# Two transformer-like layers on one core: layers written out, other FFN chunks, and another order of work where the layers meet

### Which function is being tuned?

```python
def _rms_norm(x, w):
    y = x * lax.rsqrt(jnp.mean(x * x, axis=-1, keepdims=True) + NORM_EPS)
    return y * w

def _layer(x, mod, lp, ctx=None):
    sh1, sc1, g1, sh2, sc2, g2 = jnp.split(mod, N_MOD, axis=-1)
    h = _rms_norm(x, norm1_w) * (1.0 + sc1) + sh1
    proj = h @ w_in                       # then attention, retention, Fourier mixing
    ...
    x = x + g1 * mixed
    h2 = _rms_norm(x, norm2_w) * (1.0 + sc2) + sh2
    x = x + g2 * _conv_ffn(h2, w_up, conv_w, conv_b, w_down)
    return x

def _conv_ffn(h, w_up, conv_w, conv_b, w_down):
    u = h @ w_up
    u = up[:, :-2] * conv_w[0] + up[:, 1:-1] * conv_w[1] + up[:, 2:] * conv_w[2] + conv_b
    gate, val = jnp.split(u, 2, axis=-1)
    return (jax.nn.silu(gate) * val) @ w_down

for layer in range(2):
    xp, _ = _layer(xp, mod_ctx, lp)
    xs, _ = _layer(xs, mod_lat, lp, ctx=...)
# final RMS norm of both
```

### Which lines change?

The loop over the layers is written out in Python on all five engines, so counts in waits become constants and the conditionals vanish; the inner loops stay. The FFN chunks are 6, 8, 8. At the seam TensorE's first half of the next unit waits only for banks 0 and 2 (late residuals 0 and 1), and the wait for banks 1 and 3 stands before its second half. The half tiles 3 to 7 of the first half are made as tiles 0 to 2 were: VectorE multiplies by the spread rstd, ScalarE scales and shifts into `hf` and copies to `act_hi`, VectorE subtracts. That holds for both norms (`scaled_a`, `rest_a` and `lead_a` are shared); there they replace `scaled`, `rest` and `lead`, which had scale and shift on VectorE. TensorE makes the sums of the second half ahead of k == 4 instead of k == 3, and the spread of their result ahead of k == 7 instead of after the whole half. VectorE's and ScalarE's orders at the seam change.

```diff
-CHUNKS = (8, 8, 6)
+CHUNKS = (6, 8, 8)
-U_UP = (14, 26, 38)
-U_DOWN = (22, 34, 44)
+U_UP = (14, 24, 36)
+U_DOWN = (20, 32, 44)
...
-            with pe.Fori(0, DEPTH) as L:
+            for L in range(DEPTH):
...
-                with pe.If(L < 1):
+                if L < 1:
                     def first_half_in(k):
-                        if k == 3:
+                        if k == 4:
                             sums_half(0, "1", 1)
+                        if k == 7:
+                            spread_half(0, "1", 1)
                         pe.wait_ge(h2_ok, 16 + k + 1)
                         if k % 4 == 0:
                             split_wait(1, k // 4 + 1)
 
-                    pair_free(1, 0, 0)
-                    pair_free(1, 1, 0)
+                    for t in range(2):
+                        pair_free(0, t, U_DOWN[2] + 3)
                     half_jobs(0, [0, 1], 0, [0, 2], None, first_half_in)
-                    spread_half(0, "1", 1)
+                    for t in range(2):
+                        pair_free(1, t, 0)
                     half_jobs(0, [0, 1], 1, [1, 3], job_done, lambda k: pe.wait_ge(h2_ok, 16 + KD + k + 1))
...
                 def lead_a(k, shift=24, scale=scale2, base=32 * L):
                     if k >= 3:
-                        lead(k, PIECES[0], shift, tn2_ok, base, h2_hi_ok)
-                        return
+                        act.wait_ge(h2_ok, base + k - 2)
...
                     for k in range(3):
                         lead_a(k, 0, scale1, 16)
+                    squares_half(0, 1, 1, 8, 7)
+                    lead_a(3, 0, scale1, 16)
                     split_half(1, 0, 0)
-                    lead_a(3, 0, scale1, 16)
-                    squares_half(0, 1, 1, 8, 7)
+                    lead_a(4, 0, scale1, 16)
                     split_half(1, 0, 1)
-                    lead_a(4, 0, scale1, 16)
+                    lead_a(5, 0, scale1, 16)
                     squares_half(0, 1, 2, 8, 7)
-                    lead_a(5, 0, scale1, 16)
+                    squares_half(0, 1, 3, 8, 7)
                     lead_a(6, 0, scale1, 16)
-                    squares_half(0, 1, 3, 8, 7)
                     lead_a(7, 0, scale1, 16)
...
                     if k >= 3:
                         dve.wait_ge(h2_ok, base + k - 2)
-                        ins = scaled(k, PIECES[0], PC, scale)
-                    else:
-                        ins = dve.tensor_tensor(tn[:, k % 3, 0:TH], x[:, k, 0:TH], PC[:, 0:TH], ALU.mult)
+                    ins = dve.tensor_tensor(tn[:, k % 3, 0:TH], x[:, k, 0:TH], PC[:, 0:TH], ALU.mult)
...
                     dve.wait_ge(h2_hi_ok, base + k + 1)
-                    if k >= 3:
-                        rest(k, PIECES[0], shift).then_inc(h2_ok, 1)
-                    else:
-                        dve.tensor_tensor(act_lo[:, k, 0:TH], hf[:, k % 3, :], act_hi[:, k, 0:TH].bitcast(F32),
-                                          ALU.subtract).then_inc(h2_ok, 1)
+                    dve.tensor_tensor(act_lo[:, k, 0:TH], hf[:, k % 3, :], act_hi[:, k, 0:TH].bitcast(F32),
+                                      ALU.subtract).then_inc(h2_ok, 1)
...
                     scaled_1(4)
                     rest_1(2)
+                    add_half(0, 1, 1, 8)
                     split_half(1, 0, 0)
+                    scaled_1(5)
                     rest_1(3)
-                    add_half(0, 1, 1, 8)
                     residual_late(0, 2, 40, down)
+                    residual_late(0, 3, 40, down)
                     split_half(1, 0, 1)
-                    scaled_1(5)
+                    add_half(0, 1, 2, 8)
+                    add_half(0, 1, 3, 8)
                     rest_1(4)
-                    residual_late(0, 3, 40, down)
-                    add_half(0, 1, 2, 8)
                     scaled_1(6)
-                    add_half(0, 1, 3, 8)
                     rest_1(5)
+                    powers_half(0, "1", 1)
                     scaled_1(7)
                     rest_1(6)
                     rest_1(7)
-                    powers_half(0, "1", 1)
```

More of the change, by code:

```diff
@@ L483, in _ @@
                 first_weights(b)
-            with sp.Fori(0, DEPTH) as L:
+            for L in range(DEPTH):
                 unit_in(L, 1)
-                with sp.If(L < 1):
+                if L < 1:
                     sp.dma_start(const[:, CONST_A:NCONST], const_d[:, CONST_A:NCONST]).then_inc(const_in, 16)
@@ L1465, in _ @@
                 first_lead(k)
-            with act.Fori(0, DEPTH) as L:
+            for L in range(DEPTH):
                 chain.clear()
@@ L1763, in _ @@
                         square_units(down)
-                        with act.If(L < 1):
+                        if L < 1:
                             act.wait_ge(next_used, 2 * v + 2)
@@ L1922, in _ @@
                 first_rest(k)
-            with dve.Fori(0, DEPTH) as L:
+            for L in range(DEPTH):
                 chain.clear()
@@ L2331, in powers_half, with scaled_a @@
                          c_free if h == 0 else d_free)
-                def scaled_a(k, bc=NC * L + C_USE["bc2a"], scale=scale2, base=32 * L):
+                def scaled_a(k, bc=NC * L + C_USE["bc2a"], base=32 * L):
                     if k == 0:
@@ L2344, in scaled_a, with rest_a @@
                         ins.then_inc(tn2_ok, 1)
-                def rest_a(k, shift=24, base=32 * L):
+                def rest_a(k, base=32 * L):
                     dve.wait_ge(h2_hi_ok, base + k + 1)
-                    if k >= 3:
-                        rest(k, PIECES[0], shift).then_inc(h2_ok, 1)
-                    else:
-                        dve.tensor_tensor(act_lo[:, k, 0:TH], hf[:, k % 3, :], act_hi[:, k, 0:TH].bitcast(F32),
-                                          ALU.subtract).then_inc(h2_ok, 1)
+                    dve.tensor_tensor(act_lo[:, k, 0:TH], hf[:, k % 3, :], act_hi[:, k, 0:TH].bitcast(F32),
+                                      ALU.subtract).then_inc(h2_ok, 1)
                 def scaled_b(k, bc=ND * L + D_USE["bc2b"], scale=scale2, base=32 * L):
@@ L2458, in _ @@
                     if v < 2:
-                        with dve.If(L < 1):
+                        if L < 1:
                             dve.wait_ge(next_turned, v + 1)
@@ L2484, in _ @@
                 down = U_DOWN[2] + 2
-                with dve.If(L < 1):
+                if L < 1:
                     dve.sem_inc(h_ok, 1)
-                    bc, base = C_USE["bc1a"], 16
                     def scaled_1(k):
-                        scaled_a(k, C_USE["bc1a"], scale1, 16)
+                        scaled_a(k, C_USE["bc1a"], 16)
                     def rest_1(k):
-                        rest_a(k, 0, 16)
+                        rest_a(k, 16)
                     residual_late(0, 0, 40, down)
@@ L2580, in _ @@
             pool.tensor_tensor(rstd[:, 0:NT], vsum[:, 0:NT], half[:, 0:NT], ALU.pow).then_inc(first_rs, 1)
-            with pool.Fori(0, DEPTH) as L:
+            for L in range(DEPTH):
                 for name, n in RS_USE.items():
@@ L2608, in _ @@
                     if name == "n2b":
-                        with pool.If(L < 1):
+                        if L < 1:
                             for n in range(4):
```

### What does the profiler show before the change?

The page is one execution under the profiler, slowest core; times in us unless marked ns, Lnnn a source line. Parts: engine busy times, 40 slices in busy tenths (PEclk is TensorE's granted clock), DMA queues, the critical chain, the costliest instruction groups (busy, mean ns, idle before and its releaser), DMA issues.

```text
span 1763.4 us, 32465 instructions
## 1 busy us (share of the span) xinstructions
PE 1684.7 (96%) x11901; PEld 1534.0 (87%) x11901; DVE 966.1 (55%) x1474; ACT 583.4 (33%) x1047; POOL 165.0 (9%) x140
## 2 busy tenths in 40 slices
PE   6998999999999999999979999999999999999997
PEld 4887786499999999999968787846999999999997
DVE  3234547858663466346652354587676536543665
ACT  4413226515331233123242123453433213321332
POOL 2010005600000000000001000264000000000000
PEclk8999999999999999999989999999999999999999
DMA  9553501033323323312215444101222322222212
GB/s 324 177 179 123 184 31 55 1 102 104 88 84 111 115 71 105 106 53 65 79 59 167 161 148 159 55 1 54 72 72 72 96 72 65 78 72 72 72 64 81
DMA packets 174360, 169.78 MB, mean 96 GB/s; under 512 B 10382, under 2 KB 160996, under 8 KB 173344
## 3 DMA queue, kind: packets, MB, share of 16 engines
q1 hardware_dynamic: 171456, 159.55, 28.7%
q0 software_dynamic: 2784, 8.65, 1.4%
HBM read 159.78 MB, written 8.39 MB: 95 GB/s over the span
## 4 chain that ended last, share of the span: by engine, by line
PE 57%; issue 33%; DVE 5%; DMA 2%; SPq 1%; ACT 1%; POOL 0%; DVEq 0%; ACTq 0%; POOLq 0%
PE psum L562 56%; DMA m_stage<-in_w_mod_dram 1%; DMA m_first<-in_w_mod_dram 1%; DVE mx L2122 1%; SPq L455 1%; SPq L448 0%; DVE act_lo L1845 0%; DVE tn L1838 0%; DVE mx L1975 0%; DVE x L1955 0%; DVE w_lo L1824 0%; PE psum L1137 0%; PE psum L610 0%; ACT xn L1438 0%; DVE r_bc L2139 0%
## 5 line engine op out<-in xcount | busy, mean ns | idle before, releaser
L562 PE MATMUL psum<-act_hi,w_hi 128*128 128x320 f32 x2048 | 499.3, 314 | 10.3 <-issue 5.6
L562 PE MATMUL psum<-act_lo,w_hi 128*128 128x320 f32 x2048 | 492.7, 310 | 0.9 <-issue 0.9
L562 PE MATMUL psum<-act_hi,w_lo 128*128 128x320 f32 x2048 | 491.8, 310 | 0.0
L562 PEld LDWEIGHTS psum<-act_hi,w_hi 128*128 128x128 f32 x2048 | 348.8, 189 | 20.9 <-issue 13.4
L562 PEld LDWEIGHTS psum<-act_lo,w_hi 128*128 128x128 f32 x2048 | 351.0, 189 | 1.2 <-issue 1.2
L562 PEld LDWEIGHTS psum<-act_hi,w_lo 128*128 128x128 f32 x2048 | 350.4, 189 | 0.0
L1393 ACT ACTIVATE w_hi<-w_stage 128x1024 fp32r<-128x1024 f32 x186 | 187.7, 1049 | 215.1 <-PE psum L562 154.7
L1824 DVE TENSOR_TENSOR w_lo<-w_stage,w_hi 128x1024 fp32r<-128x1024 f32 x192 | 227.6, 1222 | 36.3 <-ACT w_hi L1393 20.2
L562 PE MATMUL psum<-g_hi,w_hi 128*128 128x320 f32 x704 | 170.2, 312 | 6.5 <-DVE g_lo L2447 6.5
L562 PE MATMUL psum<-g_hi,w_lo 128*128 128x320 f32 x704 | 169.1, 310 | 0.0
L562 PE MATMUL psum<-g_lo,w_hi 128*128 128x320 f32 x704 | 169.0, 310 | 0.0
(11 more groups left out here) (277 smaller groups left out, 1959.3 us busy)
## 6 DMA issues: line engine op xcount, KB each, us to landing
w_stage<-in_w_up_dram SPq DMA_DIRECT2D x176, 256.0 KB, 3.6
m_stage<-in_w_mod_dram SPq DMA_DIRECT2D x64, 512.0 KB, 4.6
w_stage<-in_w_down_dram SPq DMA_DIRECT2D x80, 256.0 KB, 3.1
w_stage<-in_w_in_dram SPq DMA_DIRECT2D x72, 256.0 KB, 5.2
m_first<-in_w_mod_dram SPq DMA_DIRECT2D x8, 1024.0 KB, 10.9
w_stage<-in_w_out_dram SPq DMA_DIRECT2D x32, 256.0 KB, 3.5
m_next<-in_w_mod_dram POOLq DMA_DIRECT2D x16, 512.0 KB, 5.5
x_keep<-x SPq DMA_DIRECT2D x2, 2560.0 KB, 12.1
```

Of the source, the lines that this page charges most:

```text
L562: return pe.matmul(out, lhs, rhs, start=start, stop=stop, skip_group_check=True)
```

### How long did it take before?

| | |
|---|---|
| time, median of 3 runs | 1766.44 us (1763.89 to 1767.39) |
| profiled execution | 1765.48 us, span 1763.4 us |
| PE busy (matmul) | 1684.7 us, 96% of the span |
| DVE, ACT, POOL busy | 966.1 us (55%), 583.4 us (33%), 165.0 us (9%) |
| PE of the chain that ended last | 57%, "issue" 33%, DVE 5% |
| mean granted clock of TensorE | 0.989 |
| three large matmul groups of line 562 | 310 to 314 ns for each 320 columns as shown, one begun every 0.147 us |

### What happened to the run time?

Change in run time: -1.0%.

The changed kernel takes 1750.53 us (median, 1744.74 to 1752.13) against 1766.44 us (1763.89 to 1770.89) on the same chip: ratio 0.9899, 95% interval 0.9874 to 0.9923, 15.9 us faster. The profiled executions differ by 14.5 us of span, 1763.4 to 1748.9 us. PE's busy time went from 1684.7 to 1679.6 us with the same 11901 matmuls, and the instructions of all engines from 32465 to 30714.

What follows compares the result with a forecast made beforehand. TensorE, busy 96% of the span, was taken to bound the kernel, so only waits and low clock could shrink. 3.7 + 2 + 3.5 + 1 + 2.5 + 1.8 - 1.5 = 13 us gave 1753.5 us, between 1746 and 1762.

Steps and rivals of the forecast that it cites:

- the new wait frees 3.7 us: Seam: not waiting for banks 1 and 3 lets TensorE start right away, taking about 3.7 us of the 4.05 us gap.
- The low clock: At the seam: granted clock 0.74 for ten microseconds behind the 4.05 us gap, 2 us counted; 1.5 us after the sums.
- The sums' wait and the end: Eight-tile last chunk hides squares and sums: 2 us of the 2.2 us wait at the seam, 1 us at layer 1's end.
- The back edge: Loop over layers: without its back edge most of 2.68 + 0.9 us should go, 2.5 us counted.
- way to the other side: Written-out layers: five code-fetch gaps like the 2.68 us one, no seam gain, about 1775 us; chance of slower 0.05.
- The g_lo wait: Ahead of the last chunk: the 2.51 us wait shrinks by 1.8 us in layer 0, only changes place in layer 1.
- The new waits: Seam: VectorE's last residual and weight split before tile 4, ScalarE's extra pass per tile, cost about 1.5 us.

### Why was the prediction right, and which of its steps were not?

**The outcome.** 1753.5 us was forecast, with a range of 1746 to 1762 us, and 1750.5 us was measured, 15.9 us under the kernel before. That the sum of 13 us came so close is in part luck, as terms that were missing cancelled: the stretches of the timeline that the forecast had named gave 20.7 us, and 6.3 us were lost in the attention part, for which it had no term.

**Main cause.** TensorE is busy 96% of the span, and the gain is idle time and low clock taken from it around the place where the layers meet. For equal work, 11.8 us went between the sums of squares in the last down units of layer 0 and the next layer's second unit (the seam), 5.0 us ahead of these sums and 2.5 us behind that unit. The strongest single part is the chunks: with 6, 8, 8 alone the kernel took 1751.58 us against 1768.31 us (ratio 0.9901, 0.9869 to 0.9933). By the stretches of their trace the chunks gave some 11 us of the 20.7 us that the whole change gave in the same stretches, so they are the largest part and not the whole. The half jobs of the last two down units then have 24 matmuls instead of 18, and behind them VectorE gets through its chain of residuals, squares and normed tiles: the wait of 2.16 us ahead of the sums vanished, and the gap of 4.05 us ahead of the next unit fell to 1.69 us. The layers written out alone gave 0.9959 (0.9938 to 0.998), the seam's wait, passes and order alone 0.9982 (0.9961 to 1.0003). The three do not add up to the whole: in the traces they took 6.3, 3.2 and 5.1 us from the seam, 14.6 us, where all together took 11.8 us. The chunks, and the new order with the new wait, take from the same gap of 4.05 us: each alone cut it, to 1.69 and to 0.69 us.

**The step that failed: "the new wait frees 3.7 us".** The forecast saw rightly that the gap of 4.05 us was the wait for two banks that the first half of the next unit does not write, as it ended 0.16 us behind the last late residual. It had the price wrong, as it did not ask what the first half would meet next. With the new wait alone TensorE started at once and then stood for 4.51 us ahead of the second half's sums, for which VectorE had not finished the squares; the seam took 41.07 us against 40.68 us. With everything else of the change and the old wait the gap was 0.75 us and the seam 0.56 us longer than with the new one. The gap is gone in the changed kernel (the first half begins 0.15 us behind the last product), but VectorE's order and the longer jobs did nearly all of that. The timeline of the kernel before could have shown it: its last squares were added up at 902.6 us, and the tiles 5 to 7 were finished only at 903.4 to 905.5 us.

**The low clock.** For the low clock behind the gap 2 us were forecast. The ten microseconds behind it had a granted clock of 0.74 before, and from 890 to 910 us it was 1.00 after. From the first to the second half of the next unit TensorE took 13.05 us before and 10.13 us after; of the 2.9 us, 0.5 us are shorter waits and 2.4 us are clock. Behind the sums the clock gave 1.8 us, where 1.5 us were forecast.

**The sums' wait and the end.** For the wait ahead of the sums 2 us were forecast and 2.16 us went. The end of the kernel got 2.0 us shorter for equal work, where 1 us was forecast, from the longer product alone. The chunks alone took 1.4 us from it (27.1 to 25.7 us), but so did the layers written out alone (to 25.6 us), for which the forecast had no term there.

**The back edge was too small.** 2.5 us were forecast for the idle time where TensorE goes round the loop. The 2.68 us went to nothing and the 0.93 us inside the next unit too, 3.6 us, and the same happened with the layers written out alone. In the kernel before, the clock was also 0.66 between 935 and 940 us, behind these two waits, and 1.00 in the changed kernel. The forecast's way to the other side, such a gap at several places of each layer for code that must be brought in, did not come about: the changed kernel's waits on "issue" are 0.5 us in all, against 9.7 us before. The Trainium skill, page "Advanced Engine Details and Errata", section "Control Flow Timing", has a branch at some 51 ns, or 108 ns with a comparison. The gap of 2.68 us here, at the back edge of a loop around a whole layer, is far longer, so it is not the time of a branch alone; what else is in it no run here shows.

**The g_lo wait.** 1.8 us were forecast for layer 0, where the wait for the last g_lo (what is left of the gated values behind their leading part) stands ahead of the last chunk's products. It fell from 2.51 to 0.86 us, and 0.44 us came up ahead of the first down units: 1.2 us. The stretch from there up to the sums, without their wait, took 31.3 us in the kernel before and in that with only the new wait, and 29.8 us with only the layers written out and with only the seam's part, with the same wait of 2.5 us in all four. So low clock followed it in two of the four (0.66 between 850 and 855 us), and 1.5 us of the gain in this stretch is that. In layer 1 the wait changed place, as the forecast said, and the stretch got 0.6 us longer: its waits fell by 0.7 us, but the clock behind the moved wait was 0.88 and 0.78 from 1350 to 1360 us, where the kernel before kept 1.00 behind its own.

**The new waits were too large.** 1.5 us were taken off for tiles that come late. Inside the first half there is one of 0.30 us, and the wait ahead of the second half fell from 1.82 to 1.04 us.

**What was missing: the attention part.** In both layers the output projection waited 2.1 us for `act_lo` of the Fourier part instead of 0.76 us (0.79 us in layer 1), an earlier wait of 0.8 us for `mx` came up, and the stretch took 3.2 us more in layer 0 and 3.1 us in layer 1. Of the 6.3 us, 3.4 us are waits and 2.9 us are low clock (0.66 between 350 and 355 us, where it had been 1.00). The low clock cannot be put down to the change: with only the seam's part changed, loops kept and a projection wait of 0.75 us, both stretches were 1.6 us longer as well, nearly all of it clock. The wait can: all three traced kernels with written-out layers and GpSimd's work complete have 2.1 us, all four with loops have 0.8 us, whatever else of the change they have. What differs on VectorE's way to it is one pass, o_raw times r_bc: 0.69 us with loops, 1.72 us written out. GpSimd's running sums make it slow: with these nearly left out in the changed kernel it took 0.69 us, the four passes behind it 2.7 instead of 6.75 us, and the wait was gone. The page "SBUF — State Buffer" of the Trainium skill, section "Who interferes with whom", says that a VectorE instruction with two SBUF inputs contends with a GpSimd instruction that reads SBUF. By that rule, the trace agrees for the products and the differences; the reciprocals from PSUM kept 3.39 us beside GpSimd's work. The copy `act_hi`, which has one SBUF input, was slow beside that work too, 1.40 us against 0.43 us.

In the kernel before, the pass o_raw times r_bc ran at 0.69 us although GpSimd was at work, and GpSimd's six sums took 9.78 us instead of 9.13 us, so one of the two engines paid. Which one went with 0.15 us: in all four kernels with loops the pass began 1.20 us behind the first of these six sums, in the three written-out ones 1.35 us, and one such sum by itself takes 1.28 us. So the pass began ahead of GpSimd's second sum in the one case and behind its start in the other. This is read from the timelines; no run moved the pass alone, and why written-out layers shift it by 0.15 us was not tried.

**What stays open.** The low clock behind a wait of 2 us is not a fixed cost. It followed the projection's wait in the profiled execution of the changed kernel and not in that of the kernel with only the layers written out (wait 2.11 us). The first 130 us alone took between 126.5 and 134.4 us in the profiled executions. A gain of 2 to 3 us, as of the seam's passes alone, cannot be told from the times here, only from the trace. How much of the whole gain belongs to the chunks, between the 11 us of their trace and the 16.7 us of their median, is open too.

### What carries over to other kernels?

A gap that ends right behind one event has that event as its last wait, not as its price: before crediting its removal, ask for each later step of the same work when its inputs are ready. Here the freed TensorE ran into the next unfinished step, and the gap closed without a new one when VectorE's order matched the new wait and there was more work to hide behind (a longer last chunk). Rewriting loops as straight code took out the idle time at the back edge, but it also shifted VectorE against GpSimd by 0.15 us in the attention part, far from the edit, and cost 1.3 us of waiting there in each layer; so all stretches must be compared, and in each the waits apart from the clock.

### What did the runs show of the hardware that was not expected?

- VectorE's two-input passes over 128 x 512 float32 in SBUF took 0.69 us with GpSimd nearly idle and 1.65 to 1.72 us while GpSimd added tiles of the same size; a one-input copy took 0.43 us and 1.40 us; reciprocals from PSUM did not change. One such pass kept 0.69 us beside GpSimd when it began 1.20 us behind the start of GpSimd's sums instead of 1.35 us, and then the six sums took 9.78 instead of 9.13 us.
- The back edge of the long loop left TensorE idle for 2.2 to 2.7 us in three kernels with loops, and for 1.64 us in that with only the chunks changed, with another 0.6 to 1.5 us a little later; both were absent in all kernels without it.
- A wait of 2.1 to 2.5 us was followed by a lower granted clock in some executions (0.66 over 5 us) and not in others with the same wait.
